# Output projections of two feed-forward layers: six of 22 K-tile pairs by seven products in place of four, with raw slots for each block's weights

### What does this kernel compute?

```python
# block 1
h = rms_norm(x, ffn_pre_g[l])
gate, up = jnp.split(h @ w_ffn_in[l], 2, axis=-1)
x = x + rms_norm((jax.nn.silu(gate) * up) @ w_ffn_out[l], ffn_post_g[l])
# block 2
def swiglu(h, w_in, w_out):
    z = h @ w_in
    a, b = z[..., :D_FF], z[..., D_FF:]
    return (jax.nn.silu(a) * b) @ w_out
h = h + swiglu(rmsnorm(h, ffn_norm_g[i]), ffn_w_in[i], ffn_w_out[i])
return rmsnorm(h, final_norm_g)
```

### What was edited?

`FO_K` goes from 4 to 6: six of the 22 K-tile pairs go by seven products, for each of the two pairs of chunks, in both layers. The order of units and blocks (`FO_GAPS`) changes, with the first block after 8 units (was 10) and three or four units between blocks (was five to seven), and with 8 units behind the last block (was 9 or 10). A block's two raw weights and its four sums no longer go through the ring of raw slots: they have the fifth raw slot and three slots in other memory (part of `x`'s place in the first layer, of the gain rows' place in the second). VectorE makes the sums one to three places ahead of the block. The transfer of the first block's weights waits until the feed-forward layer's last product of gate and up is made, ahead of the fifth unit's transfer in the same queue. Since `x`'s place is in use longer, the eight pieces of `x` come behind the last block in the first layer, and the last two of them in the second; the final norm's gains come behind the last block too. VectorE makes a third set of activation sums.

```diff
@@ -43,9 +43,10 @@
 SILU_AT, KEEP_AT, UP_AT, MUL_AT = 3, 10, 3, 7
 FF_UNITS = FF_FIRST + FF_NEXT * (PAIRS - 1)
 FKT = FH // P
-FO_K = 4
-FO_GAPS = ((10, 0), (5, 0), (1, 4), (1, 6), (1, 8)), ((6, 0), (6, 0), (4, 3), (1, 6), (1, 9))
-FO_SUMS_AT = (6, 15)
+FO_K = 6
+FO_GAPS = (((8, 0), (3, 0), (3, 0), (1, 3), (0, 3), (0, 3), (1, 7)),
+           ((7, 0), (4, 0), (3, 1), (1, 2), (0, 3), (0, 3), (1, 7)))
+FO_SUMS_AT = (4, 12, 27)
 
 
 def out_order():
@@ -64,6 +65,7 @@
 OUT = out_order()
 OUT_END = [max(n for n, o in enumerate(OUT) if o[0] == "unit" and o[1] == c) for c in range(4)]
 OUT_OPEN = [min(n for n, o in enumerate(OUT) if o[0] == "unit" and o[1] == c) for c in range(4)]
+OUT_UNIT_AT = [n for n, o in enumerate(OUT) if o[0] == "unit"]
 OUT_AT = [n for n, o in enumerate(OUT) if o[0] == "seven" and o[3] == 0]
 KV = F_HG
 
@@ -166,8 +168,13 @@
         slot_b = [in_ht[:, 0], in_ht[:, 2], in_x[:, 1], in_x[:, 3]]
         fo_whole = at("fo_whole", [P, 2, 2, T, P], o_al)
         fo_sums = at("fo_sums", [P, 2, 4, P], o_al + 4096)
-        fo_hi = at("fo_hi", [P, FO_K, 4, P], o_ah, F32R)
-        fo_lo = at("fo_lo", [P, FO_K, 4, P], o_ah + 8192, F32R)
+        fo_hi = [at(f"fo_hi{r}", [P, 2, 3, P], o_ah + (0, 3072, 12288)[r], F32R) for r in range(FO_K // 2)]
+        fo_lo01 = [at(f"fo_lo{r}", [P, 2, 3, P], o_ah + 6144 + 3072 * r, F32R) for r in range(2)]
+        fo_lo = {"fo1": fo_lo01 + [at("fo_lo2", [P, 2, 3, P], o_x + 12288, F32R)],
+                 "fo2": fo_lo01 + [at("fo_lo3", [P, T, D], o_x, F32R)[:, :, 3 * NB:3 * NB + 3 * P].rearrange("p t (k n) -> p t k n", k=3)]}
+        in_g = at("in_g", [P, 6, NB], o_ga)
+        fo_slots = {"fo1": [in_x[:, k] for k in range(3)],
+                    "fo2": [at("in_gb", [P, 2, NB], o_gb + 4096)[:, :, :], in_g[:, 0:2, :], in_g[:, 2:4, :]]}
         fo_kept = {"fo1": at("fo_kept1", [P, T, NB], o_ga + 4096), "fo2": at("fo_kept2", [P, T, NB], o_gb)}
         fo_rest = [at("fo_rest0", [P, T, NB], o_al + 8192), at("fo_rest1", [P, T, NB], o_ah + 8192)]
         fo_step = at("fo_step", [P, NB], o_al + 12288)
...
@@ -1115,41 +1122,62 @@
 
             return SLOTS + s["u0"] + FF_FIRST - FF_NEXT + FF_NEXT * i + j + 1
 
-        def sp_behind(sp, cyc, j, src):
-
-            slot = j % SLOTS
-            sp.wait_ge(lo_done, (cyc + j // SLOTS) * SLOTS - SLOTS + slot + 1)
-            sp.sem_inc(raw_full[slot], 16)
-            sp.dma_start(raw[:, slot, :].rearrange("p (k n) -> p k n", k=2), src).then_inc(raw_full[slot], 16)
-
-        def act_seven(act, cyc, j, q, landed):
-            slot, half = j % SLOTS, NB if q == 1 else 0
+        def fo_t_no(name, c, b, key):
+            return fo_stepped(name, c, 3 * b + FO_STEP[key])
+
+        def fo_up_no(name, b):
+            return 32 + 16 * (LAYER[name] * 2 * FO_K + b + 1)
+
+        def fo_raw_no(s, r):
+            return 4 * s["u0"] + 16 * (r // SLOTS + 1) + (4 * (len(OUT) - len(OUT_UNIT_AT)) if r >= SLOTS else 0)
+
+        def fo_source(name, q):
+            return fifth if q == 0 else fo_slots[name][0][:, 1, :] if q == 1 else fo_slots[name][q - 1]
+
+        def act_seven(act, name, c, b, n, q):
+            u0 = gemms[name]["u0"]
             if q == 0:
-                act.wait_ge(ahead_in, landed)
+                act.wait_ge(ahead_in, fo_ahead_no(name, FO_K * c + b))
+            elif q == 1:
+                act.wait_ge(up_in, fo_up_no(name, FO_K * c + b))
             else:
-                act.wait_ge(raw_full[slot], (cyc + j // SLOTS) * 16 + 16)
-            act.wait_ge(unit_used, (cyc + j // SLOTS) * SLOTS + slot + 1)
-            nc.scalar.activation(wh[:, slot, half:], raw[:, slot if q else SLOTS, half:], ACT.Copy).then_inc(hi_done, 1)
-
-        def dve_seven(dve, cyc, j, q):
-            slot, half = j % SLOTS, NB if q == 1 else 0
-            dve.wait_ge(hi_done, (cyc + j // SLOTS) * SLOTS + slot + 1)
-            nc.vector.tensor_tensor(wl[:, slot, half:], raw[:, slot if q else SLOTS, half:], wh[:, slot, half:].bitcast(F32),
-                                    ALU.subtract).then_inc(lo_done, 1)
-
-        def dve_weight_sums(dve, cyc, j, landed, t2_made):
-            halves = raw[:, :, :].rearrange("p s (k n) -> p (s k) n", k=2)
-            s1, s2, s3 = ((j + q) % SLOTS for q in range(1, 4))
-            b21, b12, b22, t3, t1, t2, t4 = 2 * SLOTS + 1, 2 * s1, 2 * s1 + 1, 2 * s2, 2 * s2 + 1, 2 * s3, 2 * s3 + 1
-            dve.wait_ge(ahead_in, landed)
-            dve.wait_ge(raw_full[s1], (cyc + (j + 1) // SLOTS) * 16 + 16)
-            dve.wait_ge(lo_done, SLOTS + (cyc + (j - 1) // SLOTS) * SLOTS + (j - 1) % SLOTS + 1)
-            nc.vector.tensor_tensor(halves[:, t3:t1 + 1, :], halves[:, b12:b12 + 1, :].broadcast_to([P, 2, NB]),
-                                    halves[:, b22:b21:b21 - 1 - b22, :], ALU.add).then_inc(raw_full[s2], 16)
-            dve.wait_ge(raw_full[s2], (cyc + (j + 2) // SLOTS) * 16 + 16)
-            nc.vector.tensor_tensor(halves[:, t2, :], halves[:, t1, :], halves[:, b22, :], ALU.add).then_inc(ff_step, 1)
-            dve.wait_ge(ff_step, t2_made)
-            nc.vector.tensor_tensor(halves[:, t4, :], halves[:, t2, :], halves[:, b21, :], ALU.add).then_inc(raw_full[s3], 16)
+                act.wait_ge(ff_step, fo_t_no(name, c, b, "t1" if q == 2 else "t4"))
+            act.wait_ge(unit_used, u0 + n + 1)
+            nc.scalar.activation(quarter_of(wh, n, q), fo_source(name, q), ACT.Copy).then_inc(hi_done, 1)
+
+        def dve_seven(dve, name, n, q):
+            dve.wait_ge(hi_done, gemms[name]["u0"] + n + 1)
+            nc.vector.tensor_tensor(quarter_of(wl, n, q), fo_source(name, q), quarter_of(wh, n, q).bitcast(F32), ALU.subtract)\
+              .then_inc(lo_done, 1)
+
+        def act_out_unit(act, name, n):
+            s, r = gemms[name], OUT_UNIT_AT.index(n)
+            act.wait_ge(raw_full[r % SLOTS], fo_raw_no(s, r))
+            act.wait_ge(unit_used, s["u0"] + n + 1)
+            nc.scalar.activation(wh[:, n % SLOTS, :], raw[:, r % SLOTS, :], ACT.Copy).then_inc(hi_done, 1)
+
+        def dve_out_unit(dve, name, n):
+            s, r = gemms[name], OUT_UNIT_AT.index(n)
+            dve.wait_ge(hi_done, s["u0"] + n + 1)
+            nc.vector.tensor_tensor(wl[:, n % SLOTS, :], raw[:, r % SLOTS, :], wh[:, n % SLOTS, :].bitcast(F32), ALU.subtract)\
+              .then_inc(lo_done, 1)
+
+        def dve_weight_sum(dve, name, c, b, key):
+            up, t31, t24 = fo_slots[name]
+            k = FO_K * c + b
+            behind = OUT_AT[k - 1] + (3 if key == "t1" else 4) if k else 0
+            dve.wait_ge(lo_done, SLOTS + gemms[name]["u0"] + behind)
+            if key == "t1":
+                dve.wait_ge(ahead_in, fo_ahead_no(name, FO_K * c + b))
+                dve.wait_ge(up_in, fo_up_no(name, FO_K * c + b))
+                nc.vector.tensor_tensor(t31[:, 0, :], up[:, 0, :], up[:, 1, :], ALU.add)
+                nc.vector.tensor_tensor(t31[:, 1, :], up[:, 0, :], fifth[:, 0, :], ALU.add).then_inc(ff_step, 1)
+            elif key == "t2":
+                dve.wait_ge(ff_step, fo_t_no(name, c, b, "t1"))
+                nc.vector.tensor_tensor(t24[:, 0, :], t31[:, 1, :], up[:, 1, :], ALU.add).then_inc(ff_step, 1)
+            else:
+                dve.wait_ge(ff_step, fo_t_no(name, c, b, "t2"))
+                nc.vector.tensor_tensor(t24[:, 1, :], t24[:, 0, :], fifth[:, 1, :], ALU.add).then_inc(ff_step, 1)
 
         def pe_seven(pe, cyc, j, hi, lo, k0, sums_of, first, last, up_free):
 
...
@@ -1278,8 +1309,15 @@
 
         def pool_bring_x(pool, name, out_name):
             pool.wait_ge(x_moved, x_moved_no(name, 1))
+            u0 = SLOTS + gemms[out_name]["u0"]
+            last = OUT_AT[2 * FO_K - 1]
             for n in range(8):
-                pool.wait_ge(lo_done, SLOTS + gemms[out_name]["u0"] + 4 + 2 * n)
+                if n == (0 if out_name == "fo1" else 6):
+                    pool.wait_ge(unit_used, u0 + last + 4)
+                    at_n = last + 4 - n
+                elif n == 0:
+                    at_n = 4
+                pool.wait_ge(lo_done, u0 + at_n + n)
                 pool.dma_start(x[:, :, n * HB:(n + 1) * HB], dram_x[:, :, n * HB:(n + 1) * HB]).then_inc(x_moved, 16)
 
         def pe_quarter(pe, name, i, j):
@@ -1475,15 +1513,27 @@
             def columns(c, u):
                 return s["w"][:, 2 * u:2 * u + 2, c * NB:(c + 1) * NB]
 
-            for n, (kind, c, u, q) in enumerate(OUT):
-                if kind == "unit" and n - SLOTS not in OUT_AT:
+            def block(k):
+                c, b = OUT[OUT_AT[k]][1:3]
+                sp.dma_start(fifth, columns(2 * c, b)).then_inc(ahead_in, 16)
+                sp.dma_start(fo_slots[name][0], columns(2 * c + 1, b)).then_inc(up_in, 16)
+
+            for r, n in enumerate(OUT_UNIT_AT):
+                _, c, u, _ = OUT[n]
+                if r < SLOTS:
                     sp_unit(sp, cyc, n, columns(c, u))
-                if kind == "seven" and q == 1:
```

(75 more changed lines are left out.)

### What does the profiler show before the change?

One profiled execution on the slowest core, in us unless ns is written; L12 is line 12 of the kernel. 1 busy time (PEld: TensorE's weight loads), 2 busy tenths in 40 slices (PEclk: granted clock), 3 DMA queues, 4 the chain that ended last, 5 costly groups with the idle time before them and its releaser, 6 DMA issues.

```text
span 2389.4 us, 34793 instructions
## 1 busy us (share of the span) xinstructions
PE 2369.1 (99%) x12027; PEld 1977.8 (83%) x12027; DVE 1848.3 (77%) x2570; ACT 1398.8 (59%) x1939; POOL 195.2 (8%) x252
## 2 busy tenths in 40 slices
PE   9999999999999999999999999999999999999998
PEld 7888888887888888888887888998888888888887
DVE  5568878677899999987667535767799999997766
ACT  5665458656666666655445445655666666664444
POOL 1000000000111111200000000000121111111000
PEclk9999999999999999999999999999999999999999
DMA  7775554555889787866566775344788887867655
GB/s 233 244 217 177 165 152 165 167 186 176 273 205 248 207 230 227 222 199 208 196 212 196 219 231 168 126 140 133 241 229 243 212 246 207 234 176 242 217 179 176
DMA packets 249217, 485.23 MB, mean 203 GB/s; under 512 B 19770, under 2 KB 22074, under 8 KB 248592
## 3 DMA queue, kind: packets, MB, share of 16 engines
q1 hardware_dynamic: 216768, 410.51, 52.5%
q0 software_dynamic: 31760, 72.16, 14.9%
q10 hardware_dynamic: 576, 1.05, 0.1%
HBM read 474.21 MB, written 9.44 MB: 202 GB/s over the span
## 4 chain that ended last, share of the span: by engine, by line
PE 94%; DVE 3%; DMA 2%; ACT 1%; issue 1%; SPq 0%; ACTq 0%; DVEq 0%
PE g L1466 10%; PE g L1467 10%; PE g L1468 10%; PE g L362 6%; PE g L364 6%; PE g L363 6%; PE g L1973 4%; PE g L1975 4%; PE g L1974 4%; PE m L1294 3%; PE m L1295 3%; PE m L1293 3%; PE g L1294 2%; PE g L1295 2%; PE g L1293 2%; DMA raw<-in_w_ffn_out 1%
## 5 line engine op out<-in xcount | busy, mean ns | idle before, releaser
L350 DVE TENSOR_TENSOR wl<-raw,wh 128x1024 fp32r<-128x1024 f32 (+1 forms) x500 | 601.0, 1216 | 328.5 <-ACT wh L346 321.7
L346 ACT ACTIVATE wh<-raw 128x1024 fp32r<-128x1024 f32 (+1 forms) x499 | 519.1, 1052 | 468.1 <-PE g L364 128.8
L1466 PE MATMUL g<-wh,act_hi 128*128 128x512 f32 x640 | 250.5, 391 | 0.0
L1468 PE MATMUL g<-wh,act_lo 128*128 128x512 f32 x640 | 249.3, 390 | 0.0
L1467 PE MATMUL g<-wl,act_hi 128*128 128x512 f32 x640 | 249.3, 389 | 0.0
L1232 ACT ACTIVATE wh<-in_x 128x1024 fp32r<-128x1024 f32 (+1 forms) x160 | 152.7, 955 | 106.6 <-PE g L1468 69.5
L1466 PE MATMUL g<-wh,ht_hi 128*128 128x512 f32 x544 | 212.1, 390 | 0.3 <-DVE wl L350 0.3
L1467 PE MATMUL g<-wl,ht_hi 128*128 128x512 f32 x544 | 211.8, 389 | 0.0
L1468 PE MATMUL g<-wh,ht_lo 128*128 128x512 f32 x544 | 211.8, 389 | 0.0
L1394 DVE TENSOR_TENSOR wl<-raw,wh 128x1024 fp32r<-128x1024 f32 x160 | 195.5, 1222 | 13.1 <-ACT wh L1389 3.4
L362 PE MATMUL g<-wh,act_hi 128*128 128x512 f32 x512 | 203.3, 397 | 0.9 <-DVE wl L350 0.4
(11 more groups left out here) (546 smaller groups left out, 5116.8 us busy)
## 6 DMA issues: line engine op xcount, KB each, us to landing
raw<-in_w_in SPq DMA_DIRECT2D x111, 512.0 KB, 4.5
raw<-in_w_ffn_in SPq DMA_DIRECT2D x106, 512.0 KB, 4.8
raw<-in_ffn_w_in SPq DMA_DIRECT2D x106, 512.0 KB, 4.8
raw<-in_w_ffn_out SPq DMA_DIRECT2D x88, 512.0 KB, 5.3
raw<-in_ffn_w_out SPq DMA_DIRECT2D x88, 512.0 KB, 5.2
raw<-in_nsa_w_in SPq DMA_DIRECT2D x80, 512.0 KB, 4.3
raw<-in_w_out SPq DMA_DIRECT2D x32, 512.0 KB, 4.3
raw<-in_nsa_w_out SPq DMA_DIRECT2D x32, 512.0 KB, 4.9
```

Of the source, the lines that this page charges most:

```text
L346: nc.scalar.activation(wh[:, j % SLOTS, 0:n], raw[:, j % SLOTS, 0:n], ACT.Copy).then_inc(hi_done, 1)
L350: nc.vector.tensor_tensor(wl[:, j % SLOTS, 0:n], raw[:, j % SLOTS, 0:n], wh[:, j % SLOTS, 0:n].bitcast(F32), ALU.subtract).then_inc(lo_don ...
L1466: nc.tensor.matmul(dst, h, whk, start=(t in starts and k == 0), stop=False)
L1468: ins = nc.tensor.matmul(dst, l, whk, start=False, stop=(last and k == 1))
```

### How long did it take before?

| | before |
|---|---|
| time, median of 3 runs | 2389.59 us (2388.85 to 2390.91) |
| the profiled execution's own time | 2391.39 us |
| its span | 2389.4 us |
| TensorE (PE) busy | 2369.1 us, 99% |
| VectorE (DVE) busy | 1848.3 us, 77% |
| ScalarE (ACT) busy | 1398.8 us, 59% |
| GpSimd (POOL) busy | 195.2 us, 8% |
| DMA | 485.23 MB, mean 203 GB/s |
| mean granted TensorE clock | 0.999 of full speed |
| chain that ended last | PE 94%, DVE 3%, DMA 2%, ACT 1%, issue 1% |

### Faster or slower?

Change in run time: +1.1%.

The changed kernel takes 2416.68 us (median of 4 runs, 2416.15 to 2417.03) against 2389.74 us (4 runs, 2388.85 to 2390.91): 1.0112 of the time before, 95% interval 1.0095 to 1.013, some 27 us slower. The forecast was 2386.6 us, with a time within 0.2% of before as the likeliest outcome.

The account below looks back on a forecast made before the run. TensorE, busy 99% of the span, was taken to bound both output projections. With 5.4 us of matmuls saved and no new waits: 2384.2 us; 2.4 us of estimated losses gave 2386.6 us, range 2383.8 to 2390.4.

Parts of the forecast that it names:

- The saving: Both output projections: a block has 21 matmuls where two units have 24; eight more blocks save 24 matmuls, 5.4 us.
- The term for the opening: Projection start: fifth unit's weights are ready late, losing 1 to 2 us in the first layer, less in the second.
- The steady part should hold: Between the projections' borders: VectorE's some 10.8 us for a block and three units fit within TensorE's 12.9 us.
- The ends of the projections: First layer's end: x's last piece leaves only after the last conversion, takes 4.8 us; 0 to 2 us may be lost.
- the slow case of 2393 us: Late x and gains, and late opening, each cost about 2 us in both layers; blocks starve for weights; chance 0.10.

### Why was the prediction wrong?

- **The saving** was right. Eight more blocks of 21 matmuls for 24, at 0.227 us each, are 5.4 us. The records show 24 matmuls fewer and the pace of full speed unchanged, six starts in 1.36 us. It never showed as time: all kernels with the change were slower than before.
- **The main cause of the slowdown is that the weights of both projections' opening came too late.** The queue held the fifth unit's transfer until the last product of gate and up was made, and put the first block's 1 MB ahead of it. ScalarE waited 11.11 us for these weights and TensorE 4.24 us in the first layer and 3.01 us in the second. With the wait and the block's transfers put behind the seventh unit's, and nothing else, the kernel took 2401.1 us and not 2416.7: 15.6 of the 27 us. With only the 1 MB put back there, and the wait left early, 8.8 us came back; the wait by itself, put into the kernel before, cost 5.0 us. These shares are known to a few us, as single executions of the 2401.1 us kernel range from 2396 to 2406 us. They are not all opening: TensorE's waits there, 7.7 us in the two layers together, went, and in the second layer so did 2.6 us of the wait ahead of the second block, while in the first that wait grew by 1.3 us.
- **The term for the opening was named and mis-sized.** The prediction had this mechanism and gave it 1 to 2 us in the first layer and less in the second, where no other row would be loading. They were 4.24 and 3.01 us, and in the second layer a piece of x was in transfer. The prediction took a landing of 6.6 us, the median of transfers in that stretch before, though the fifth unit now had 1 MB ahead of it and another 1 MB (the gain rows) beside it: the fifth unit's weights took 8.6 us from their issue to ScalarE's start, and two conversions follow. TensorE was also through with the four units ahead at 1048.1 us, not at 1048.9.
- **A wait was priced at its own length.** Behind each of the four long waits, 2.69 us or more, seven or eight matmuls ran at 1.2 GHz, starting 0.43 us apart; behind the 3.01 us wait four at full speed came first. The granted clock was 0.72 and 0.66 in two 5 us stretches of the first layer. By the starts this is some 1.6 us each, 6.4 us together. Another 1 us or so lies at the end of the first projection, behind a wait of 1.71 us. Behind waits of up to 1.5 us the clock stayed at full speed. Over the kernel there were 18.8 us of new waits, and TensorE's busy time was 11.5 us above its count of matmuls, of which these 7.4 us are low clock. The Trainium skill says in "TensorE: Matmul & The Clock Gate", section "What's actually happening", that the throttled clock is the default and activity releases it; the trace agrees, as all five of these stretches stand behind idle time.
- **"The steady part should hold" was the step that failed by its reasoning.** The prediction set 10.8 us of VectorE's work for a block and three units against 12.9 us of TensorE's, a sum over a period. It left out that a set of activation sums (2.9 us) stood in the same place as the second block's first weight sums, and behind VectorE's wait for that block's weights, 1.05 us in the first layer and 2.56 us in the second. In all six stalls of this kind, over three kernels, TensorE waited about 1.6 us longer than VectorE did. A block's four places last TensorE 4.8 us, 21 matmuls, while four units last 10.9 us, so by this count four places of lead are worth less than half the time there. TensorE waited 2.69 us in the first layer and 4.18 us in the second. With the second and third set of activation sums moved four places later in the order, from 12 and 27 to 16 and 31, the kernel took 2409.0 us, 7.7 us less. With this and the later block transfers together it took 2393.5 us, 23.2 us less: the two gains add. The late weights of the second block are a third part, whose own price no run shows.
- **The ends of the projections** were given 0 to 2 us, in the first layer alone. With the two causes above taken away, 8.2 us are left over the count of matmuls: 5.1 us of waits and 2.8 us of busy time (some of it low clock) in the profiled execution. Waits inside the projections are 2.2 us where they were 0.8. At the ends four waits for the last units' weights sum to 2.7 us, and the largest group of waits for the rows of x is 4.0 us where it was 2.9. At the first projection's end the DMA engines are full while x comes in (a share of 1.02 at 361 GB/s), and the last unit's weights came so late that ScalarE waited 2.69 us for them; the unit before it waited for VectorE, which had other sums to make first. How much the late x costs is not shown, since no run took it away.

The range of 2383.8 to 2390.4 us, and even the slow case of 2393 us, which had a chance of 0.10, were too low, since each of the losses was priced as a wait on its own and none as one that lowers the clock or eats the lead of the next stage.

### What carries over to other kernels?

An in-order queue that must wait for one buffer should have the transfers that need no wait ahead of it: here moving one wait and 1 MB by three places in the queue was worth 15.6 us. Count an engine's lead in the time that its buffers last the consumer, place by place, not as a mean over a period; where the places get shorter, the same number of slots covers less. Price a long stall of a dense TensorE stage at its length and the slow matmuls behind it (here 1.6 to 2.5 us behind waits of 2.7 to 4.2 us), and see that no two bursts of work of the producing engine fall in one place of the order.

### What did the runs show of the hardware?

A wait of 3.99 us in a row of dense matmuls was followed by about eleven that started 0.43 us apart, then 0.23 us again; one of 2.69 us by about seven. One of 3.01 us was followed by four at full speed and only then by eight slow ones. Waits of 0.2 to 1.5 us were followed by no stretch of lower clock. At the end of the first projection, where other waits stand close by, one of 1.71 to 1.75 us was followed by a granted clock of 0.66 to 0.85 for 5 us in four kernels and by full speed in a fifth (the one with the block's transfers and their wait later). "TensorE: Matmul & The Clock Gate" of the Trainium skill, section "Wait — 56ns, not 53.3ns?", has 426.7 ns from start to start for 512 columns at the lower clock, which the trace confirms (0.42 to 0.43 us), and 215.7 ns at the higher one. There the trace differs: these fp32r matmuls start 226 to 227 ns apart, and the measured figure is the one to use.
